# Moving the normalisation after attention behind the next job's eviction, with three staging tiles, and giving the rotary temporaries one buffer each

## The chip, the cores and the metric

The program runs on the 8 cores of one Trainium2 chip, each core with its own share of the tokens and no exchange between cores. The metric is the device time in microseconds of the slowest core. A core has TensorE (PE, with its weight loads PEld), VectorE (DVE), ScalarE (ACT), GpSimd (POOL) and SyncE (SP, here only for DMA).

## What is computed

One layer of a trunk with two head groups, sandwich norms and adaLN modulation. Only the attention half touches this change:

```python
def diff_attention(q, k, v, lam):
    ...
        s = jnp.einsum('bqhmd,bkhmd->bhmqk', qblk, k).astype(jnp.float32) * scale
        p = jax.nn.softmax(s, axis=-1)
        a = p[:, :, 0] - lam * p[:, :, 1]
        return jnp.einsum('bhqk,bkhe->bqhe', a.astype(v.dtype), v)
...
q = axial_rope(q); k = axial_rope(k)
o = diff_attention(q, k_all, v_all, lam)
att = rms_norm(o, g_subln) * (1.0 - lam_init) * jax.nn.silu(g_att)
out = jnp.concatenate([att, lru], axis=-1) @ w_out
```

There are 8 heads with two softmax maps each (64 columns per map), values 128 wide, 4096 latent tokens of which a core owns 2048 queries, 512 cached context keys, and 512 prompt tokens per core in two sequences of 256 that attend only to themselves.

## The kernel before

The kernel is a recorded program. Each helper (`mm`, `tr` on PE, `act` on ACT, `dve`, `pool`, `dma`) appends an operation to one list with the names it reads and writes, and `Prog.add` derives the waits from these names: a writer waits for the last writer and for all readers of the same name since. Each engine then runs its own operations strictly in the order in which the list was written, and waits on semaphores. So a name stands for a buffer, and the order of the Python code is the order of every queue. Because all instructions go through the helpers, the profile shows one line per helper: L243 is `mm`, L247 `tr`, L251 `act`, L257 `dve` and `pool`.

The attention stage runs over 8 heads. Within a head the work comes in this order:

1. **Rotary groups** (lines 541 to 565). 12 groups `gi` of 512 columns, 8 of keys and 4 of queries. A group is 8 matmuls of 128x512 into bank `pb`, a copy to `qb` on ACT, a product with the cosine on DVE into `rt1`, one matmul with a permutation matrix into bank `pb+1`, a product with the sine on DVE into `rt2`, and an addition of `rt1` and `rt2` on POOL. The last two steps are `rope_finish`, which is called for group `gi-1` after the 8 matmuls of group `gi`. So DVE's order is sine of `gi-1`, cosine of `gi`, sine of `gi`, and so on. `rt1` and `rt2` have two buffers each, by parity of the group.
2. **The drain** (lines 566 to 567): what the attention of the previous head left in its list `pending` is run here: `part2` and `part3` of its last three jobs.
3. **Values and gates** (the v stage, from line 568), then the prompt projections.
4. **Attention jobs** (`attention_jobs`): jobs 0 to 3 have 512 queries and 36 key tiles each, jobs 4 and 5 are the two prompt sequences with 256 queries and 2 key tiles. Per key tile: two score matmuls, one exponential on ACT, and 8 (or 4) matmuls with the values into regions of banks 4 to 6; the scores are written two tiles ahead.

When the last tile of a job is done, `finish` (line 476) evicts the regions from PSUM to `avs` with two or three copies on DVE, then, still on DVE, takes reciprocals of the denominators, scales and combines the two maps, and sums the squares into `ssj`; 12 instructions for a 512-query job, 8 for a prompt job. The later steps are put on `pending`: `part2` (two small activations on ACT, logarithm and exponential, that turn the sum of squares into a factor) is due 8 tiles later and `part3` (gating on DVE, transposes on PE into bank 7, a copy on DVE, a DMA to `mix_d`) 11 tiles later. After each tile the loop runs entries from the front of this list:

```python
            while pending and pending[0][0] <= idx:
                pending.pop(0)[1]()
```

Only the front entry is looked at. Job 3 is followed by only 4 prompt tiles, so its `part2` and `part3`, and everything behind them in the list, are left over for the drain of the next head. After head 7 the drain runs at once, and a fence (all engines wait for all) leads into the RG-LRU stage, which is followed by the output projection.

Of the kernel before, what the change touches and what calls it, by code (L numbers as in the profile page):

```python
# [187 lines left out]
def build_program():  # L188
# [70 lines left out]
    def dve(name, reads, writes, *args, **kw):  # L259
        veng("vector", name, reads, writes, *args, **kw)  # L260

    def pool(name, reads, writes, *args, **kw):
        veng("gpsimd", name, reads, writes, *args, **kw)
# [11 lines left out]
    nlam = ar.alloc([2], F32)  # L275
# [8 lines left out]
    cosT = ar.alloc([T_S], F32)  # L284
    sinT = ar.alloc([T_S], F32)
# [87 lines left out]
    for g in range(9):  # L373
        j = 0 if g < 8 else 1
        pb = (g % 2) * 4
        for i in range(4):
# [7 lines left out]
            for kc in range(8):  # L384
                b_ = pb + kc // 2
                tr(bank_bf(b_)[:, (kc % 2) * 512 + i * 128:(kc % 2) * 512 + (i + 1) * 128], xn[i][:, kc * 128:(kc + 1) * 128],
                   [("xn", i)], [("ps", b_)])
        for kc in range(8):
            b_ = pb + kc // 2
# [14 lines left out]
    kT = ar.alloc([512 + T_S], BF16)  # L404
    qT = ar.alloc([T_OWN], BF16)
# [6 lines left out]
    nk_st = ar.alloc([4, 128], F32)  # L412
    nv_st = ar.alloc([4, 128], F32)
    Et = [ar.alloc([2, 512], BF16) for _ in range(3)]
    rt1 = [ar.alloc([512], F32) for _ in range(2)]
    qb = [ar.alloc([512], BF16) for _ in range(2)]
    rt2 = [ar.alloc([512], F32) for _ in range(2)]
    o_all = ar.alloc([20, 128], F32)
    o1 = ar.alloc([4, 128], F32)
    rden = ar.alloc([8], F32)  # L420
    avs = ar.alloc([8, 129], F32)
    ssj = ar.alloc([3, 4], F32)
    att_b = ar.alloc([12, 128], BF16)
    mixo = [ar.alloc([512], BF16) for _ in range(3)]
# [12 lines left out]
    def attention_jobs(jobs, h):  # L437
        items = []
        for ji, jb in enumerate(jobs):
            for kt in range(len(jb[0])):  # L440
                items.append((ji, kt))

        def region(r):
            return bank(4 + r // 3)[:, (r % 3) * 129:(r % 3) * 129 + 129]

        def issue_S(idx):
            ji, kt = items[idx]
            kT_tiles, v_tiles, q_ap, nq, o_tile0, rd_extra = jobs[ji]
            ss_ = idx % 2
            es = idx % 3  # L450
            ka, kkey = kT_tiles[kt]
            for m in range(2):
                mm(bank(2 * ss_ + m)[:, 0:nq], ka[m * 64:(m + 1) * 64, :], q_ap[m * 64:(m + 1) * 64, :], True, True,
                   [kkey] + rd_extra, [("ps", 2 * ss_ + m)])
            if nq == 512:
                act(Et[es].rearrange("p a b -> p (a b)"), psum[:, 2 * ss_:2 * ss_ + 2, :].rearrange("p a b -> p (a b)"), AF.Exp,
                    [("ps", 2 * ss_), ("ps", 2 * ss_ + 1)], [("E", es)], scale=0.125)
            else:
                act(Et[es][:, :, 0:nq], psum[:, 2 * ss_:2 * ss_ + 2, 0:nq], AF.Exp, [("ps", 2 * ss_), ("ps", 2 * ss_ + 1)], [("E", es)], scale=0.125)

        def issue_AV(idx):
            ji, kt = items[idx]
            kT_tiles, v_tiles, q_ap, nq, o_tile0, rd_extra = jobs[ji]
            nqs = nq // 128
            nkt = len(kT_tiles)
            es = idx % 3
            va, vkey = v_tiles[kt]
            for m in range(2):
                for qs in range(nqs):
                    r = m * nqs + qs  # L470
                    mm(region(r), Et[es][:, m, qs * 128:(qs + 1) * 128], va, (kt == 0 and r % 3 == 0), kt == nkt - 1,
                       [("E", es), vkey], [("ps", 4 + r // 3)], skip=True)
            if kt == nkt - 1:
                finish(ji)

        def finish(ji):
            kT_tiles, v_tiles, q_ap, nq, o_tile0, rd_extra = jobs[ji]
            nqs = nq // 128
            nreg = 2 * nqs
            nb = (nreg + 2) // 3  # L480
            for b_ in range(nb):
                n_in = min(3, nreg - 3 * b_)
                dve("tensor_copy", [("ps", 4 + b_)], ["avs"], avs[:, 3 * b_:3 * b_ + n_in, :].rearrange("p a b -> p (a b)"),
                    bank(4 + b_)[:, 0:n_in * 129])
            dve("reciprocal", ["avs"], ["rden"], rden[:, 0:nreg], avs[:, 0:nreg, 128])
            dve("tensor_scalar", ["rden", "nlam"], ["rden"], rden[:, nqs:nreg], rden[:, nqs:nreg], nlam[:, 0:1], None, ALU.mult)
            for qs in range(nqs):
                r1, r2 = qs, nqs + qs
                dve("tensor_scalar", ["avs", "rden"], ["o1"], o1[:, qs, :], avs[:, r1, 0:128], rden[:, r1:r1 + 1], None, ALU.mult)
                dve("scalar_tensor_tensor", ["avs", "rden", "o1"], [("o", o_tile0 + qs)], o_all[:, o_tile0 + qs, :],  # L490
                    avs[:, r2, 0:128], rden[:, r2:r2 + 1], o1[:, qs, :], ALU.mult, ALU.add)
            sl = ji % 3
            okk = [("o", o_tile0 + qs) for qs in range(nqs)]
            dve("tensor_tensor", okk + ["o1"], ["o1"], o1[:, 0:nqs, :], o_all[:, o_tile0:o_tile0 + nqs, :], o_all[:, o_tile0:o_tile0 + nqs, :], ALU.mult)
            dve("tensor_reduce", ["o1"], [("ssj", sl)], ssj[:, sl, 0:nqs], o1[:, 0:nqs, :], AX.X, ALU.add)

            def part2():
                act(ssj[:, sl, 0:nqs], ssj[:, sl, 0:nqs], AF.Ln, [("ssj", sl)], [("ssj", sl)], scale=1.0 / 128, bias=EPS)
                act(ssj[:, sl, 0:nqs], ssj[:, sl, 0:nqs], AF.Exp, [("ssj", sl)], [("ssj", sl)], scale=-0.5)

            def part3():
                for qs in range(nqs):
                    t_ = o_tile0 + qs
                    dve("scalar_tensor_tensor", [("o", t_), ("ssj", sl), ("gatt", t_ // 4)], [("att", sl)], att_b[:, sl * 4 + qs, :], o_all[:, t_, :],
                        ssj[:, sl, qs:qs + 1], gatt[:, t_, :], ALU.mult, ALU.mult)
                for qs in range(nqs):
                    tr(bank_bf(7)[:, qs * 128:(qs + 1) * 128], att_b[:, sl * 4 + qs, :], [("att", sl)], [("ps", 7)])
                dve("tensor_copy", [("ps", 7)], [("mixo", sl)], mixo[sl][:, 0:nq], bank_bf(7)[:, 0:nq])
                dma("sync", mix_d[h * 128:(h + 1) * 128, o_tile0 * 128:o_tile0 * 128 + nq], mixo[sl][:, 0:nq], [("mixo", sl)], [], ("mixo", sl))

            pending.append([cur[0] + 8, part2])
            pending.append([cur[0] + 11, part3])

        pending = []
        cur = [0]
        n = len(items)
        issue_S(0)
        if n > 1:
            issue_S(1)
        for idx in range(n):  # L520
            cur[0] = idx
            if idx + 2 < n:
                issue_S(idx + 2)
            issue_AV(idx)
            while pending and pending[0][0] <= idx:
                pending.pop(0)[1]()
        return pending

    pend_prev = [[]]
    for h in range(8):  # L530
# [10 lines left out]
        def rope_finish(gi):  # L541
            isq = gi >= 8
            g = gi - 8 if isq else gi
            pb = (gi % 2) * 2
            s_ = gi % 2
            mm(bank(pb + 1), pmat, qb[s_], True, True, [("qb", s_), "pmat"], [("ps", pb + 1)])
            dve("tensor_tensor", [("ps", pb + 1), "sinT"], [("rt2", s_)], rt2[s_], bank(pb + 1), sinT[:, g * 512:(g + 1) * 512], ALU.mult)
            if isq:
                pool("tensor_tensor", [("rt1", s_), ("rt2", s_)], [("qT", g)], qT[:, g * 512:(g + 1) * 512], rt1[s_], rt2[s_], ALU.add)
            else:  # L550
                pool("tensor_tensor", [("rt1", s_), ("rt2", s_)], [("kT", g)], kT[:, 512 + g * 512:512 + (g + 1) * 512], rt1[s_], rt2[s_], ALU.add)

        for gi in range(12):
            isq = gi >= 8
            g = gi - 8 if isq else gi
            c0 = 0 if isq else 128
            pb = (gi % 2) * 2
            s_ = gi % 2
            for kc in range(8):
                mm(bank(pb), w[:, kc, c0:c0 + 128], hT[:, kc, g * 512:(g + 1) * 512], kc == 0, kc == 7, [wk, ("hT", g)], [("ps", pb)])  # L560
            if gi >= 1:
                rope_finish(gi - 1)
            act(qb[s_], bank(pb), AF.Copy, [("ps", pb)], [("qb", s_)])
            dve("tensor_tensor", [("ps", pb), "cosT"], [("rt1", s_)], rt1[s_], bank(pb), cosT[:, g * 512:(g + 1) * 512], ALU.mult)
        rope_finish(11)
        while pend_prev[0]:
            pend_prev[0].pop(0)[1]()
# [1 line left out]
        for i0 in range(0, 16, 2):  # L569
            pb = (i0 // 2) % PBMOD  # L570
# [10 lines left out]
        for i0 in range(16, 32, 4):  # L581
            pb = (i0 // 4) % 4
# [13 lines left out]
        for i in range(4):  # L596
            pb = 2 + i % 2
# [388 lines left out]
```

How the kernel before makes its waits and increments, by code:

```python
                def run(eng):  # L131
                    waited = {}
                    for op in per_eng[ename]:
                        for d in op.deps:
                            k = ("dma", d.dma_key) if d.is_dma else ("eng", d.eng)
                            if waited.get(k, 0) >= d.ordinal:
                                continue
                            waited[k] = d.ordinal
                            eng.wait_ge(sems[k], d.ordinal)
                        ins = op.fn(eng)
                        if op.signal:
                            k = ("dma", op.dma_key) if op.is_dma else ("eng", op.eng)
                            ins.then_inc(sems[k], 16 if op.is_dma else 1)
                    for k, v in cnt.items():
                        if k[0] == "dma" and dma_owner.get(k[1]) == ename and waited.get(k, 0) < v:
                            eng.wait_ge(sems[k], v)
```

## Time and profile before

| | |
|---|---|
| median of 3 runs | 2898.6 us (2898.49 to 2901.09) |
| profiled execution, its own time | 2899.17 us |
| span of its slowest core (core 6) | 2897.6 us; all cores 2891.0 to 2897.6 us |
| busy share of the span | PE 75%, ACT 60%, DVE 38%, POOL 16% |
| mean granted TensorE clock | 0.878 on core 6 |

The span is what the trace covers; some 1.6 us lie around it. Stages on core 6: set-up, norms and transposes to about 175 us, the 8 attention heads to about 1950 us (some 220 us each), RG-LRU to about 2700 us, the output projection to the end. Busy shares are averages over these stages. The granted clock is the share of full speed that the throttle gave TensorE: 1.00 is 2.4 GHz, 0.50 is 1.2 GHz.

### The profile page before, as it was taken

The numbers are of one execution on the slowest core, as the hardware profiler recorded it, in microseconds if no ns is written. First come the engines' busy times: TensorE is split into PE (matmuls) and PEld (weight loads), VectorE is DVE, ScalarE is ACT, GpSimd is POOL, SyncE is SP. The second block draws the span as 40 slices with busy tenths as digits, with TensorE's granted clock in tenths as the row PEclk, the third lists the DMA queues.
The fourth block names the chain that finished last, engine by engine and source line by source line (L and its number), as shares of the span: only waits on it lengthen the run. The fifth ranks groups of instructions, "written<-read, shape, count | busy, mean of one in ns | idle before, by whom it ended". The sixth has DMA issues, their size and how long they took to land.

```text
span 2897.6 us, 50437 instructions; the slowest of 8 cores (2891.0 to 2897.6 us)
## 1 busy us (share of the span) xinstructions
PE 2173.7 (75%) x17872; PEld 1239.4 (43%) x17872; DVE 1101.0 (38%) x2053; ACT 1747.6 (60%) x2385; POOL 458.7 (16%) x390
## 2 busy tenths in 40 slices
PE   1369979979979979989988988966654575554297
PEld 0236546546546546546546545532221222211143
DVE  1642242242241241241242242233666766666111
ACT  1627947946946955955955964964556565565011
POOL 2021021021021021021011011001222222222143
PEclk9779999989989999999999999987766777766599
DMA  9811001001001001001000000002000000000586
GB/s 208 232 33 25 7 7 25 7 7 25 7 6 26 5 5 29 5 5 29 5 5 14 5 5 12 5 9 27 17 17 0 17 17 17 17 8 2 118 216 184
DMA packets 105189, 102.13 MB, mean 35 GB/s; under 512 B 53744, under 2 KB 89840, under 8 KB 104432
## 3 DMA queue, kind: packets, MB, share of 16 engines
q0 software_dynamic: 44800, 45.13, 9.2%
q1 hardware_dynamic: 60144, 53.78, 6.6%
q8 instruction: 149, 2.44, 0.3%
q14 instruction: 96, 0.79, 0.1%
HBM read 98.91 MB, written 26.23 MB: 43 GB/s over the span
## 4 chain that ended last, share of the span: by engine, by line
PE 58%; ACT 14%; DVE 11%; issue 10%; DMA 5%; POOL 1%; DVEq 0%; ACTq 0%; POOLq 0%; SPq 0%
PE psum L243 56%; ACT arena L251 12%; DVE arena L257 11%; DMA arena<-w_ada 2%; PE psum L247 2%; ACT L251 1%; DMA arena<-w_out 1%; DMA arena<-mix_d 1%; ACT arena L253 1%; DVEq L139 0%; POOL arena L257 0%; DMA arena<-w_lru 0%; DMA arena<-ck 0%; ACTq L139 0%; POOL arena L267 0%
## 5 line engine op out<-in xcount | busy, mean ns | idle before, releaser
L243 PE MATMUL psum<-arena 128*128 128x129 bf16 (+6 forms) x17392 | 2120.1, 282 | 574.0 <-DVE arena L257 308.5
L243 PEld LDWEIGHTS psum<-arena 128*128 128x128 bf16 (+1 forms) x17392 | 1198.3, 99 | 1491.0 <-issue 1024.1
L251 ACT ACTIVATE arena<-psum 128x1024 bf16<-128x1024 f32 (+5 forms) x1568 | 1271.3, 931 | 574.9 <-PE psum L243 449.1
L257 POOL TENSOR_TENSOR arena<-arena 128x512 bf16<-128x512 f32 (+5 forms) x276 | 383.9, 1394 | 987.4 <-DVE arena L257 585.4
L257 DVE COPY arena<-psum 128x387 f32<-128x387 f32 (+5 forms) x248 | 100.2, 415 | 876.9 <-PE psum L243 813.8
L257 DVE SCALAR_TENSOR_TENSOR arena<-arena 128x128 bf16<-128x128 f32 (+6 forms) x473 | 261.9, 556 | 257.1 <-ACT arena L251 179.0
L251 ACT ACTIVATE arena<-arena 128x512 f32<-128x512 f32 (+6 forms) x364 | 186.0, 529 | 91.4 <-DVE arena L257 68.2
L251 ACT ACT_TABLE_LOAD x67 | 86.0, 1283 | 234.4 <-PE psum L243 145.8
L251 ACT ACTIVATE arena<-psum,arena 128x512 f32<-128x512 f32 (+2 forms) x274 | 162.4, 629 | 64.4 <-PE psum L243 34.6
L257 DVE TENSOR_TENSOR arena<-psum,arena 128x512 f32<-128x512 f32 (+2 forms) x201 | 127.3, 673 | 117.2 <-PE psum L243 112.1
L247 PE MATMUL psum<-arena 128*128 128x128 bf16 x480 | 60.4, 287 | 137.2 <-DVE arena L257 117.2
L257 DVE TENSOR_TENSOR_SCAN arena<-arena 128x1024 f32<-128x1024 f32 (+2 forms) x72 | 132.5, 1868 | 5.6 <-DVE arena L257 1.6
L253 ACT ACTIVATE arena<-psum 128x1024 bf16<-128x1024 f32 x20 | 20.5, 1024 | 173.3 <-PE psum L243 173.3
L257 DVE TENSOR_SCALAR arena<-arena 128x128 f32<-128x128 f32 (+6 forms) x323 | 106.4, 330 | 39.4 <-DVE arena L257 5.5
L267 POOL DMA_DIRECT2D arena<-cv x8 | 6.0, 749 | 718.1 <-PE psum L243 718.1
L257 DVE SCALAR_TENSOR_TENSOR arena<-arena,psum 128x256 f32<-128x256 f32 (+2 forms) x136 | 63.0, 468 | 143.0 <-ACT arena L251 143.0
L257 DVE TENSOR_TENSOR arena<-arena 128x256 f32<-128x256 f32 (+3 forms) x139 | 102.1, 754 | 27.5 <-ACT arena L251 21.5
L247 PEld LDWEIGHTS psum<-arena 128*128 128x128 bf16 x480 | 42.1, 127 | 153.9 <-issue 152.0
L257 DVE TENSOR_SCALAR arena<-psum,arena 128x512 f32<-128x512 f32 (+2 forms) x134 | 84.2, 628 | 29.3 <-ACT arena L251 17.4
L257 DVE RECIPROCAL arena<-arena 128x1 f32<-128x1 f32 (+2 forms) x104 | 18.3, 176 | 166.4 <-ACT arena L251 161.0
L257 DVE CAST arena<-psum 128x256 bf16<-128x256 f32 (+1 forms) x72 | 32.6, 453 | 106.7 <-PE psum L243 106.1
L269 POOL DMA_DIRECT2D nk<-arena x8 | 6.3, 794 | 303.9 <-DVE arena L257 303.9
(25 smaller groups left out, 203.9 us busy)
## 6 DMA issues: line engine op xcount, KB each, us to landing
arena<-xs SPq DMA_DIRECT2D x48, 512.0 KB, 6.7
arena<-mix_d SPq DMA_DIRECT2D x20, 512.0 KB, 6.8
arena<-w_att POOLq DMA_DIRECT2D x8, 1024.0 KB, 11.4
y_s<-arena POOLq DMA_DIRECT2D x16, 512.0 KB, 6.1
arena<-w_ada POOLq DMA_DIRECT2D x12, 512.0 KB, 32.0
mix_d<-arena SPq DMA_DIRECT2D x40, 128.0 KB, 1.7
arena<-xp SPq DMA_DIRECT2D x8, 512.0 KB, 4.6
arena<-w_lru POOLq DMA_DIRECT2D x8, 512.0 KB, 7.7
```

Of the source, the lines that this page charges most:

```text
L243: P.add("tensor", lambda e: e.matmul(out, lhsT=lhsT, rhs=rhs, start=start, stop=stop, skip_group_check=skip), reads, writes)
L247: P.add("tensor", lambda e: e.transpose(out=out, in_=in_, identity=ident), list(reads) + ["ident"], writes)
L251: P.add("scalar", lambda e: e.activation(out=out, in_=in_, func=func, scale=scale, bias=bias), reads, writes)
L253: P.add("scalar", lambda e: e.activation(out=out, in_=in_, func=func, scale=scale, bias=bias, accum_out=accum), reads, writes)
L257: P.add(eng, lambda e: getattr(e, name)(*args, **kw), reads, writes)
L267: P.add(eng, lambda e: e.dma_start(out=out, in_=in_, max_dma_last_dim=4096), reads, writes, dma_key=key)
L269: P.add(eng, lambda e: e.dma_start(out=out, in_=in_), reads, writes, dma_key=key)
```

## The change

Three things are changed. The tile `avs` and the reciprocals `rden` get three buffers, one per job modulo 3. All of `finish` but the eviction copies goes into a new entry `part1b` on `pending`, due 2 tiles later, ahead of `part2` and `part3`. The rotary temporaries `rt1` and `rt2` get one buffer each, and one name, so that the waits follow the single buffer.

```diff
-    rt1 = [ar.alloc([512], F32) for _ in range(2)]
+    rt1_ = ar.alloc([512], F32)
+    rt1 = [rt1_, rt1_]
...
-    rt2 = [ar.alloc([512], F32) for _ in range(2)]
+    rt2_ = ar.alloc([512], F32)
+    rt2 = [rt2_, rt2_]
...
-    rden = ar.alloc([8], F32)
-    avs = ar.alloc([8, 129], F32)
+    rden = ar.alloc([3, 8], F32)
+    avs = [ar.alloc([8, 129], F32) for _ in range(3)]
...
             nb = (nreg + 2) // 3
+            sl = ji % 3
+            av_ = avs[sl]
+            rd_ = rden[:, sl, :]
             for b_ in range(nb):
                 n_in = min(3, nreg - 3 * b_)
-                dve("tensor_copy", [("ps", 4 + b_)], ["avs"], ...
+                dve("tensor_copy", [("ps", 4 + b_)], [("avs", sl)], ...
-            dve("reciprocal", ["avs"], ["rden"], ...
...
+            def part1b():
+                dve("reciprocal", [("avs", sl)], [("rden", sl)], ...
...
+            pending.append([cur[0] + 2, part1b])
             pending.append([cur[0] + 8, part2])
             pending.append([cur[0] + 11, part3])
...
-            dve("tensor_tensor", [("ps", pb + 1), "sinT"], [("rt2", s_)], rt2[s_], ...
+            dve("tensor_tensor", [("ps", pb + 1), "sinT"], ["rt2"], rt2[s_], ...
...
-                pool("tensor_tensor", [("rt1", s_), ("rt2", s_)], [("qT", g)], ...
+                pool("tensor_tensor", ["rt1", "rt2"], [("qT", g)], ...
...
-            dve("tensor_tensor", [("ps", pb), "cosT"], [("rt1", s_)], rt1[s_], ...
+            dve("tensor_tensor", [("ps", pb), "cosT"], ["rt1"], rt1[s_], ...
```

No instruction is added or removed, and the orders of PE, ACT, POOL and SP are the same. DVE's order changes at two places.

The first is the end of a head's attention on DVE, shown here for the first head. Before: the last two instructions of job 3's normalisation (128x512, 128x4), then the eviction of job 4 (copies of 387 and 129 columns) and the beginning of job 4's normalisation.

```order
L257 TENSOR_TENSOR arena<-arena 128x512
L257 TENSOR_REDUCE arena<-arena 128x4
L257 COPY arena<-psum 128x387
L257 COPY arena<-psum 128x129
L257 RECIPROCAL arena<-arena 128x4
L257 TENSOR_SCALAR arena<-arena 128x2
```

With the change: the eviction of job 3 (three copies), the eviction of job 4, and only then the normalisation of job 3.

```order
L257 COPY arena<-psum 128x387 x2
L257 COPY arena<-psum 128x258
L257 COPY arena<-psum 128x387
L257 COPY arena<-psum 128x129
L257 RECIPROCAL arena<-arena 128x8
L257 TENSOR_SCALAR arena<-arena 128x4
```

So job 4's eviction moves ahead of job 3's normalisation, and job 4's own normalisation is no longer here.

The second place is the drain on DVE, after the rotary groups of the next head (24 products, two per group). Before: the gating of jobs 3, 4 and 5 (4, 2 and 2 instructions), each with the copy of its transposes.

```order
L257 TENSOR_TENSOR arena<-psum,arena 128x512 x24
L257 SCALAR_TENSOR_TENSOR arena<-arena 128x128 x4
L257 COPY arena<-psum 128x512
L257 SCALAR_TENSOR_TENSOR arena<-arena 128x128 x2
L257 COPY arena<-psum 128x256
L257 SCALAR_TENSOR_TENSOR arena<-arena 128x128 x2
L257 COPY arena<-psum 128x256
```

With the change, from the gating of job 3 to the copy of job 4:

```order
L257 SCALAR_TENSOR_TENSOR arena<-arena 128x128 x4
L257 COPY arena<-psum 128x512
L257 RECIPROCAL arena<-arena 128x4
L257 TENSOR_SCALAR arena<-arena 128x2
L257 TENSOR_SCALAR arena<-arena 128x128
L257 SCALAR_TENSOR_TENSOR arena<-arena 128x128
L257 TENSOR_SCALAR arena<-arena 128x128
L257 SCALAR_TENSOR_TENSOR arena<-arena 128x128
L257 TENSOR_TENSOR arena<-arena 128x256
L257 TENSOR_REDUCE arena<-arena 128x2
L257 SCALAR_TENSOR_TENSOR arena<-arena 128x128 x2
L257 COPY arena<-psum 128x256
```

The 8 instructions of job 4's normalisation now stand between the copy of job 3 and the gating of job 4; those of job 5 stand likewise before the gating of job 5.

The third place keeps its order and changes its waits: the first rotary products on DVE of a head, cosine 0, sine 0, cosine 1, sine 1, cosine 2 (`s_gpsimd` is POOL's semaphore). Before:

```order
L257 TENSOR_TENSOR arena<-psum,arena 128x512 [waits s_tensor,s_scalar]
L257 TENSOR_TENSOR arena<-psum,arena 128x512 [waits s_tensor]
L257 TENSOR_TENSOR arena<-psum,arena 128x512 [waits s_scalar]
L257 TENSOR_TENSOR arena<-psum,arena 128x512 [waits s_tensor]
L257 TENSOR_TENSOR arena<-psum,arena 128x512 [waits s_vector,s_gpsimd,s_scalar]
```

With the change:

```order
L257 TENSOR_TENSOR arena<-psum,arena 128x512 [waits s_tensor,s_scalar]
L257 TENSOR_TENSOR arena<-psum,arena 128x512 [waits s_tensor]
L257 TENSOR_TENSOR arena<-psum,arena 128x512 [waits s_vector,s_gpsimd,s_scalar]
L257 TENSOR_TENSOR arena<-psum,arena 128x512 [waits s_vector,s_tensor]
L257 TENSOR_TENSOR arena<-psum,arena 128x512 [waits s_gpsimd,s_scalar,s_vector]
```

Before, cosine 2 is the first to wait for POOL, and waits for the addition of group 0, two groups back. With one buffer cosine 1 waits for the addition of group 0, cosine 2 for that of group 1, and so on: one group back.

## Rows read from the trace of the kernel before

**Rows 1.** The page, section 4: the chain that ended last, by engine.
```profile
PE 58%; ACT 14%; DVE 11%; issue 10%; DMA 5%; POOL 1%; DVEq 0%; ACTq 0%; POOLq 0%; SPq 0%
```

**Rows 2.** Stretches around the end of head 1: us, busy and count per engine, clock, DMA.
```profile
600.00:620.00 20.00, 10.72 (x79) 5.82 (x77) 13.83 (x38) 5.36 (x9) 0.00 (x0) 0.83 0.00 1
620.00:641.00 21.00, 19.70 (x91) 8.62 (x89) 13.96 (x23) 6.85 (x16) 13.34 (x11) 1.00 0.01 1
641.00:648.00 7.00, 1.14 (x9) 0.69 (x10) 4.55 (x11) 0.02 (x1) 1.87 (x2) 0.54 0.08 25
```

**Rows 3.** Timeline of DVE, end of head 1 to head 2: start, us, instruction, idle before.
```profile
602.81 1.76 DVE L257 COPY arena<-psum 128x387 f32<-128x387 f32 x3 [21.88 <-PE psum L243]
...
610.11 0.95 DVE L257 COPY arena<-psum 128x387 f32<-128x387 f32 x2
...
614.01 0.42 DVE L257 TENSOR_REDUCE arena<-arena 128x2 f32<-128x256 f32 x1
614.34 0.95 DVE L257 COPY arena<-psum 128x387 f32<-128x387 f32 x2
...
618.24 0.42 DVE L257 TENSOR_REDUCE arena<-arena 128x2 f32<-128x256 f32 x1
...
618.91 1.88 DVE L257 TENSOR_TENSOR arena<-psum,arena 128x512 f32<-128x512 f32 x3
```

**Rows 4.** Timeline of PE, the same stretch.
```profile
604.18 0.77 PE L243 MATMUL psum<-arena 128*128 128x129 bf16 x7 [0.34 <-DVE arena L257]
610.80 1.11 PE L243 MATMUL psum<-arena 128*128 128x129 bf16 x8 [5.86 <-DVE arena L257]
```

**Rows 5.** Timeline of DVE and, below, PE after the rotary groups of head 2.
```profile
641.30 2.63 DVE L257 SCALAR_TENSOR_TENSOR arena<-arena 128x128 bf16<-128x128 f32 x4
...
647.82 0.37 PE L247 MATMUL psum<-arena 128*128 128x128 bf16 x2 [1.33 <-DVE arena L257]
```

**Rows 6.** Timeline of DVE: last reduction of a 512-query job, head 7.
```profile
1933.51 0.69 DVE L257 TENSOR_REDUCE arena<-arena 128x4 f32<-128x512 f32 x1
```

**Rows 7.** Timeline of ACT: the two activations that follow it.
```profile
1934.29 0.50 ACT L251 ACTIVATE arena<-arena 128x4 f32<-128x4 f32 x2 [4.92 <-DVE arena L257]
```

**Rows 8.** Timeline of all engines, head 1: activations and the gating that follows.
```profile
577.42 0.56 ACT L251 ACTIVATE arena<-arena 128x4 f32<-128x4 f32 x2
...
578.08 1.72 DVE L257 SCALAR_TENSOR_TENSOR arena<-arena 128x128 bf16<-128x128 f32 x4 [2.27 <-ACT arena L251]
```

**Rows 9.** Timeline of DVE: one rotary group of head 2.
```profile
625.90 1.29 DVE L257 TENSOR_TENSOR arena<-psum,arena 128x512 f32<-128x512 f32 x2 [0.65 <-PE psum L243]
```

**Rows 10.** Timeline of POOL: rotary additions of head 2, then first and last of head 6.
```profile
620.40 1.26 POOL L257 TENSOR_TENSOR arena<-arena 128x512 bf16<-128x512 f32 x1 [45.80 <-DVE arena L257]
...
626.79 1.27 POOL L257 TENSOR_TENSOR arena<-arena 128x512 bf16<-128x512 f32 x1 [0.73 <-DVE arena L257]
...
640.33 2.54 POOL L257 TENSOR_TENSOR arena<-arena 128x512 bf16<-128x512 f32 x2 [0.68 <-DVE arena L257]
...
1501.19 1.26 POOL L257 TENSOR_TENSOR arena<-arena 128x512 bf16<-128x512 f32 x1 [45.93 <-DVE arena L257]
...
1523.11 2.53 POOL L257 TENSOR_TENSOR arena<-arena 128x512 bf16<-128x512 f32 x2 [0.91 <-DVE arena L257]
```

**Rows 11.** Timeline of POOL, RG-LRU stage: an addition that DVE waits for.
```profile
2238.88 5.27 POOL L257 TENSOR_TENSOR arena<-arena 128x256 f32<-128x256 f32 x2 [0.86 <-ACT arena L251]
```

**Rows 12.** Timeline of DVE, RG-LRU stage: the instruction released by it.
```profile
2244.32 2.29 DVE L257 SCALAR_TENSOR_TENSOR arena<-arena 128x2048 bf16<-128x2048 f32 x1 [4.55 <-POOL arena L257]
```

**Rows 13.** Stretches with TensorE partly busy, columns as in rows 2.
```profile
2180.00:2184.00 4.00, 1.34 (x4) 0.42 (x5) 2.27 (x4) 3.81 (x7) 1.81 (x2) 1.00 0.00 0
2184.00:2188.00 4.00, 4.00 (x12) 1.50 (x11) 1.99 (x3) 3.79 (x7) 1.96 (x3) 0.57 0.00 0
...
2740.00:2744.00 4.00, 4.00 (x11) 1.46 (x10) 0.00 (x0) 0.00 (x0) 0.00 (x0) 0.50 0.00 0
...
2760.00:2764.00 4.00, 2.42 (x12) 1.15 (x13) 1.45 (x2) 0.96 (x3) 1.04 (x1) 1.00 1.01 243
```

More of the change, by code:

```diff
@@ L480, in finish @@
             nb = (nreg + 2) // 3
+            sl = ji % 3
+            av_ = avs[sl]
+            rd_ = rden[:, sl, :]
             for b_ in range(nb):
                 n_in = min(3, nreg - 3 * b_)
-                dve("tensor_copy", [("ps", 4 + b_)], ["avs"], avs[:, 3 * b_:3 * b_ + n_in, :].rearrange("p a b -> p (a b)"),
+                dve("tensor_copy", [("ps", 4 + b_)], [("avs", sl)], av_[:, 3 * b_:3 * b_ + n_in, :].rearrange("p a b -> p (a b)"),
                     bank(4 + b_)[:, 0:n_in * 129])
-            dve("reciprocal", ["avs"], ["rden"], rden[:, 0:nreg], avs[:, 0:nreg, 128])
@@ L486, in finish @@
[L486 to L491, printed above, removed]
@@ L492, in finish @@
-            sl = ji % 3
-            okk = [("o", o_tile0 + qs) for qs in range(nqs)]
-            dve("tensor_tensor", okk + ["o1"], ["o1"], o1[:, 0:nqs, :], o_all[:, o_tile0:o_tile0 + nqs, :], o_all[:, o_tile0:o_tile0 + nqs, :], ALU.mult)
-            dve("tensor_reduce", ["o1"], [("ssj", sl)], ssj[:, sl, 0:nqs], o1[:, 0:nqs, :], AX.X, ALU.add)
+            okk = [("o", o_tile0 + qs) for qs in range(nqs)]
+            def part1b():
+                dve("reciprocal", [("avs", sl)], [("rden", sl)], rd_[:, 0:nreg], av_[:, 0:nreg, 128])
+                dve("tensor_scalar", [("rden", sl), "nlam"], [("rden", sl)], rd_[:, nqs:nreg], rd_[:, nqs:nreg], nlam[:, 0:1], None, ALU.mult)
+                for qs in range(nqs):
+                    r1, r2 = qs, nqs + qs
+                    dve("tensor_scalar", [("avs", sl), ("rden", sl)], ["o1"], o1[:, qs, :], av_[:, r1, 0:128], rd_[:, r1:r1 + 1], None, ALU.mult)
+                    dve("scalar_tensor_tensor", [("avs", sl), ("rden", sl), "o1"], [("o", o_tile0 + qs)], o_all[:, o_tile0 + qs, :],
+                        av_[:, r2, 0:128], rd_[:, r2:r2 + 1], o1[:, qs, :], ALU.mult, ALU.add)
+                dve("tensor_tensor", okk + ["o1"], ["o1"], o1[:, 0:nqs, :], o_all[:, o_tile0:o_tile0 + nqs, :], o_all[:, o_tile0:o_tile0 + nqs, :], ALU.mult)
+                dve("tensor_reduce", ["o1"], [("ssj", sl)], ssj[:, sl, 0:nqs], o1[:, 0:nqs, :], AX.X, ALU.add)
@@ L546, in rope_finish @@
             mm(bank(pb + 1), pmat, qb[s_], True, True, [("qb", s_), "pmat"], [("ps", pb + 1)])
-            dve("tensor_tensor", [("ps", pb + 1), "sinT"], [("rt2", s_)], rt2[s_], bank(pb + 1), sinT[:, g * 512:(g + 1) * 512], ALU.mult)
+            dve("tensor_tensor", [("ps", pb + 1), "sinT"], ["rt2"], rt2[s_], bank(pb + 1), sinT[:, g * 512:(g + 1) * 512], ALU.mult)
             if isq:
-                pool("tensor_tensor", [("rt1", s_), ("rt2", s_)], [("qT", g)], qT[:, g * 512:(g + 1) * 512], rt1[s_], rt2[s_], ALU.add)
+                pool("tensor_tensor", ["rt1", "rt2"], [("qT", g)], qT[:, g * 512:(g + 1) * 512], rt1[s_], rt2[s_], ALU.add)
             else:
-                pool("tensor_tensor", [("rt1", s_), ("rt2", s_)], [("kT", g)], kT[:, 512 + g * 512:512 + (g + 1) * 512], rt1[s_], rt2[s_], ALU.add)
+                pool("tensor_tensor", ["rt1", "rt2"], [("kT", g)], kT[:, 512 + g * 512:512 + (g + 1) * 512], rt1[s_], rt2[s_], ALU.add)
         for gi in range(12):
@@ L563, in build_program @@
             act(qb[s_], bank(pb), AF.Copy, [("ps", pb)], [("qb", s_)])
-            dve("tensor_tensor", [("ps", pb), "cosT"], [("rt1", s_)], rt1[s_], bank(pb), cosT[:, g * 512:(g + 1) * 512], ALU.mult)
+            dve("tensor_tensor", [("ps", pb), "cosT"], ["rt1"], rt1[s_], bank(pb), cosT[:, g * 512:(g + 1) * 512], ALU.mult)
         rope_finish(11)
```

## The prediction

> **What bounds the kernel now.** I read the chain that ended last first. TensorE carries 58% of it, VectorE 11%, GpSimd 1% [rows 1]: GpSimd's 16% busy costs almost nothing today. Then I cut the passage from one head to the next into stretches, because the change lies only there [rows 2]. In the 20 us around the end of head 1's attention VectorE is busy for 13.83 us and TensorE for 10.72; in the rotary groups that follow TensorE is busy for 19.70 of 21 us at clock 1.00 (2.4 GHz); in the drain behind them TensorE has 1.14 of 7 us. So TensorE sets the pace in the rotary groups, and waits for VectorE before and after them.
>
> VectorE's timeline shows the first of these two waits [rows 3]. Job 3's copies start at 602.81, job 4's only at 610.11, behind job 3's normalisation. TensorE has finished job 4 at 604.95 and waits 5.86 us for that eviction [rows 4]. At every other job end the next job has 36 key tiles and VectorE is otherwise idle (the 21.88 us before 602.81 [rows 3]); the copies come first there already, so deferring what follows them gains nothing. `part2` is due 6 tiles after `part1b` there, so nobody waits longer either.
>
> **The change, part by part.**
>
> *Job 4's eviction earlier (a gain).* Job 3's copies end at 602.81 + 1.76 = 604.57. Job 4's can start when TensorE is done, 604.95, plus about 0.1 for the signal: 605.05. They take 0.95, to 606.00. Then comes job 3's normalisation, which takes 610.11 - 604.57 = 5.54, to 611.54; job 5's copies, 0.95, to 612.49 (TensorE has long finished job 5: it needs 1.11 after job 4's eviction [rows 4]); and 0.25 later, as now between the last reduction's end at 618.66 and 618.91, the first cosine product: 612.74 instead of 618.91 [rows 3]. The next head's rotary groups start **6.17 us earlier**.
>
> *Two normalisations in the drain (a loss).* Job 4's and job 5's `part1b` do not run at their due time: the list is served from the front, job 3's `part2` is due 8 tiles on, and only 4 tiles are left. So they stand in the next head's drain, between the gatings. All there is serial: gating on VectorE, transposes on TensorE, copy on VectorE, next job; and the v stage's matmuls stand behind the last transposes in TensorE's queue, which today end at 647.82 + 0.37 [rows 5]. Nothing covers the drain. One normalisation takes from the end of the copies (610.11 + 0.95 = 611.06) to the end of its reduction (614.43) 3.37 us [rows 3]. Behind it the two activations of `part2`, which today run long before, come onto the path: reduction end 1934.20 to start 1934.29 is 0.09 [rows 6, 7], 0.50 for the pair [rows 7], and 0.10 from their end at 577.98 to the gating at 578.08 [rows 8]. Together 0.69. Two jobs cost 2 x (3.37 + 0.69) = **8.12 us**.
>
> The two together are +1.95 at the end of a head. It happens 8 times (after head 7 the drain follows at once, and the next stage waits for all engines): **+15.6 us**.
>
> *One buffer for `rt1` and `rt2` (a loss).* The cosine of group `gi` overwrites what the addition of `gi-1` reads on GpSimd, and that addition needs the sine of `gi-1`, which stands just ahead on VectorE. So cosine, sine, addition become a ring. Its steps: cosine to sine 0.59 (three products back to back take 1.88 [rows 3], two 1.29 [rows 9]); sine start to addition start 0.89, from 625.90 [rows 9] to 626.79 [rows 10]; the addition 1.27 [rows 10]; its end to the release of VectorE 0.17, from 2244.15 [rows 11] to 2244.32 [rows 12], the nearest row in which VectorE waits for GpSimd. The trace has no such wait in the rotary groups. The sum is **2.92 us a group**.
>
> TensorE needs less than that. Its 8 matmuls of group `gi+1` wait for the cosine of `gi-1` to free the bank, one ring ahead, and the sine waits for the permutation of its group; at today's pace of some 1.93 us for 9 matmuls (21.2 us for 11 groups, next) this is ready in time. Today the 12 additions of head 2 start from 620.40 to 641.60 (the second of the pair at 640.33), 21.2 us for 11 steps; head 6, whose first groups run slow, takes 23.2 [rows 10]. Five further heads are within 0.2 us of head 2, head 4 is like head 6: 6 x 21.2 + 2 x 23.2 = 173.6. With the ring 8 x 11 x 2.92 = 257.0. **+83.4 us**. The cover that goes is the second buffer: it hid GpSimd's 1.27 us and both hand-overs beside TensorE.
>
> The Trainium skill (GPSIMD Engine Reference, section "Elementwise — side-by-side cycle accounting") gives a two-input addition on GpSimd some 2.6 cycles an element, as an estimate 1.11 us for 512 at 1.2 GHz. By that figure the ring would be 2.76 and the forecast 14 us lower; this trace has 1.27 us, and that is used.
>
> *Buffers of `avs`, `rden`*: three tiles instead of one cost nothing, since no instruction is added and no earlier reader stood in the way on another engine.
>
> **Sum.** 15.6 + 83.4 = +99.0 us. Against the profiled execution: 2899.17 + 99.0 = 2998.2. Its time lies 0.6 above the median of 2898.6, so the median should be **2998 us** (+3.4%).
>
> *Bounds.* GpSimd's release could come with the end of the addition (0 instead of 0.17): -15 us. The gating of job 3 takes 2.63 beside GpSimd's last additions [rows 5] and 1.72 without [rows 8]; with only one addition left beside it, it could lose up to 0.9 in 7 drains: -6. Both give 2977. Above, hand-overs of 0.3 in place of 0.17 give +11; more than that only the clock gives, below.
>
> **Rivals.**
>
> *The clock falls in the rotary groups.* They would use TensorE for some 1.93 of 2.92 us, about two thirds, where now it is nearly full. In the RG-LRU stage, after 4 us with 1.34 busy, the clock went to 0.57 in the next 4 [rows 13]; but a stretch with 2.42 of 4 busy kept 1.00 [rows 13], and the gaps here are about 1 us each. At 0.50 (1.2 GHz) a 4 us stretch holds 11 matmuls of 512 columns [rows 13] where today's pace holds some 18, so 9 take some 3.9 us and TensorE becomes the bound. If all groups ran so: 8 x 11 x (3.9 - 2.92) = +86, 3084 us; if half did, 3041. The Trainium skill (TensorE: Matmul & The Clock Gate, section "Why this matters for your kernels") warns of long idle gaps between bursts of matmuls, not short ones; by it this rival does not happen. No run here shows twelve such groups in a row. Chance 0.13.
>
> *The wait for GpSimd binds less than it seems*, because the profile's spans on GpSimd are rough. At today's pace only the ends of heads remain: 2914 us. Against it: an addition's end and the start it releases are 0.17 apart in [rows 11, 12]. Chance 0.04.
>
> *Not slower: VectorE's slack takes everything.* In a rotary group VectorE is idle for 0.65 us [rows 9]. If the late normalisations fitted into such gaps ahead of the drain, and the ring did not bind, the 6.17 us at 7 passages would stay: 2855 us. It decides where ring and drain together add less than 6.17 us a head, so a group of at most 2.0 us even with the drain free. Against it: VectorE's order is fixed and puts the normalisations behind the 24 products, so the drain alone adds 8.12. Chance 0.03.
>
> **How the numbers follow.** The forecast has 0.80. The range runs from its lower bound of 2977 to half the low-clock rival, 3041, which leaves out the far part of that rival, the 0.07 of the last two and little of the forecast itself. About 0.2% (6 us) is what a measurement of this kernel can tell from no change. All cases but the last are slower by more than that; of its 0.03, 0.02 go to faster and 0.01 to no change.
>
> **What would show it.** In the changed profile: at a head's end TensorE waits some 0.8 us, not 5.86, for job 4's eviction; additions on GpSimd start 2.9 us apart in all 12 groups, with VectorE waiting for GpSimd in between; TensorE's gap between the rotary groups and the v stage grows by about 8 us; the granted clock stays 1.00 in the groups. A pace near 1.93 would refute the ring; one near 3.9 with a clock of 0.50 would make the first rival right; a head's end that gains with no growth of the drain would refute my reading of the list.

## The result and the profile after

| | before | after |
|---|---|---|
| median | 2900.86 us (10 runs) | 3002.52 us (10 runs) |
| ratio, 95% interval | | 1.0352 [1.0339, 1.0366] |
| profiled execution, its own time | 2899.17 us | 3000.19 us |
| span of its slowest core | 2897.6 us (core 6) | 2998.7 us (core 5) |
| mean granted TensorE clock, that core | 0.878 | 0.876 |

The change makes the kernel 3.5% slower; the span grows by 101.1 us. (Where a ratio below differs from that of the medians beside it, runs with a disturbed die are in the medians and not in the ratio.)

The first line of the chain that ended last (shares of the span by engine), which answers to [rows 1]:

```profile
PE 53%; ACT 14%; DVE 12%; issue 12%; DMA 5%; POOL 4%; DVEq 1%; ACTq 0%; POOLq 0%; SPq 0%
```

GpSimd has gone from 1% to 4% of the chain with the same additions as before. VectorE's waits for GpSimd in total (waiting line, what it waited for: us in total, times, longest):

```profile
DVE arena L257 <- POOL arena L257: 190.1, 111, 4.6
```

Before, this was 48.1 us in 24 waits: 87 more waits, about one for each of the 88 steps between rotary groups (8 heads, 11 steps each).

GpSimd's timeline of the kernel after, in head 2 (start us, busy us, then the group, and in brackets the idle time ahead and who ended it), which answers to [rows 10]:

```profile
638.40 1.26 POOL L257 TENSOR_TENSOR arena<-arena 128x512 bf16<-128x512 f32 x1 [39.72 <-DVE arena L257]
641.32 1.27 POOL L257 TENSOR_TENSOR arena<-arena 128x512 bf16<-128x512 f32 x1 [1.66 <-DVE arena L257]
...
670.51 1.26 POOL L257 TENSOR_TENSOR arena<-arena 128x512 bf16<-128x512 f32 x1 [1.60 <-DVE arena L257]
```

The additions start some 2.92 us apart (638.40 to 641.32), 32.1 us for the 11 steps of the head against 21.2 before. Each waits some 1.7 us for VectorE. VectorE's timeline from the end of head 1's attention to the drain in head 2, which answers to [rows 3, 5, 9]:

```profile
626.89 0.56 DVE L257 COPY arena<-psum 128x387 f32<-128x387 f32 x1 [21.88 <-PE psum L243]
...
629.15 0.56 DVE L257 COPY arena<-psum 128x387 f32<-128x387 f32 x1 [0.36 <-PE psum L243]
...
630.09 0.20 DVE L257 RECIPROCAL arena<-arena 128x8 f32<-128x8 f32 x1
...
636.85 1.28 DVE L257 TENSOR_TENSOR arena<-psum,arena 128x512 f32<-128x512 f32 x2
639.77 1.29 DVE L257 TENSOR_TENSOR arena<-psum,arena 128x512 f32<-128x512 f32 x2 [1.64 <-POOL arena L257]
...
669.02 1.29 DVE L257 TENSOR_TENSOR arena<-psum,arena 128x512 f32<-128x512 f32 x2 [1.57 <-POOL arena L257]
670.23 2.60 DVE L257 SCALAR_TENSOR_TENSOR arena<-arena 128x128 bf16<-128x128 f32 x4
673.67 0.42 DVE L257 COPY arena<-psum 128x512 bf16<-128x512 bf16 x1 [0.84 <-PE psum L247]
674.01 0.17 DVE L257 RECIPROCAL arena<-arena 128x4 f32<-128x4 f32 x1
...
676.85 0.42 DVE L257 TENSOR_REDUCE arena<-arena 128x2 f32<-128x256 f32 x1
677.96 0.81 DVE L257 SCALAR_TENSOR_TENSOR arena<-arena 128x128 bf16<-128x128 f32 x2 [0.69 <-ACT arena L251]
```

Three things are to be seen. Job 4's copies (629.15) now start right behind job 3's and ahead of job 3's reciprocals (630.09). Before each pair of products VectorE stands 1.6 us for GpSimd: a wait in the rotary groups that the trace of before did not have. And between the gatings of job 3 and job 4 now lies job 4's normalisation (674.01 to 677.27), then 0.69 us of waiting for ScalarE's two activations.

TensorE in the same stretch, which answers to [rows 4, 5]:

```profile
629.97 1.07 PE L243 MATMUL psum<-arena 128*128 128x129 bf16 x8 [0.87 <-DVE arena L257]
...
640.60 2.10 PE L243 MATMUL psum<-arena 128*128 128x512 bf16 x9 [0.82 <-DVE arena L257]
643.60 2.10 PE L243 MATMUL psum<-arena 128*128 128x512 bf16 x9 [0.89 <-DVE arena L257]
...
672.98 0.59 PE L247 MATMUL psum<-arena 128*128 128x128 bf16 x4 [5.75 <-DVE arena L257]
678.91 0.37 PE L247 MATMUL psum<-arena 128*128 128x128 bf16 x2 [5.35 <-DVE arena L257]
684.76 0.37 PE L247 MATMUL psum<-arena 128*128 128x128 bf16 x2 [5.48 <-DVE arena L257]
```

The wait for job 4's eviction is 0.87 us instead of 5.86. In each rotary group TensorE now stands 0.8 to 0.9 us, and in the drain it stands three times for more than 5 us. The windows of that stretch (start:end, length, busy and count of PE, PEld, DVE, ACT, POOL, then the granted clock, the DMA share and GB/s) answer to [rows 2, 13]:

```profile
640.00:644.00 4.00, 2.51 (x11) 1.03 (x12) 2.29 (x4) 0.86 (x2) 1.27 (x1) 1.00 0.00 0
664.00:668.00 4.00, 2.48 (x10) 0.90 (x10) 1.81 (x3) 0.90 (x3) 1.61 (x2) 1.00 0.00 0
```

TensorE is busy for about two thirds and keeps the granted clock of 1.00 (2.4 GHz) to the end. Heads 1, 3, 4, 5 and 6 begin otherwise; two windows of head 1:

```profile
404.00:408.00 4.00, 3.85 (x11) 1.44 (x12) 1.29 (x2) 0.35 (x1) 1.26 (x1) 0.57 0.00 0
408.00:412.00 4.00, 2.69 (x13) 1.09 (x12) 1.98 (x3) 0.84 (x2) 1.36 (x2) 1.00 0.00 0
```

The first group there runs at 0.57, with TensorE full, and the rest at 1.00. In heads 3 to 6 the clock also goes down to some 0.5 (1.2 GHz) for about one group and comes back; before, this happened in heads 4 and 6 (head 6 is in [rows 10]).

### The profile page after: what moved, and what is told of

The parts are those of the page before. It is cut to its first block, busy times and chain, and to the rows that moved or that the text cites. A ratio compares the mean times of both kernels' runs of the same rounds, so it can differ in the third digit from the quotient of the medians.

```text
span 2998.7 us, 50437 instructions; the slowest of 8 cores (2991.9 to 2998.7 us)
## 1 busy us (share of the span) xinstructions
PE 2185.2 (73%) x17872; PEld 1233.3 (41%) x17872; DVE 1099.9 (37%) x2053; ACT 1749.9 (58%) x2385; POOL 458.9 (15%) x390
## 4 chain that ended last, share of the span: by engine, by line
PE 53%; ACT 14%; DVE 12%; issue 12%; DMA 5%; POOL 4%; DVEq 1%; ACTq 0%; POOLq 0%; SPq 0%
PE psum L243 51%; DVE arena L257 12%; ACT arena L251 12%; POOL arena L257 3%; DMA arena<-w_ada 2%; PE psum L247 1%; ACT L251 1%; DMA arena<-w_out 1%; DMA arena<-mix_d 1%; DVEq L139 1%; ACT arena L253 0%; DMA arena<-ck 0%; ACTq L139 0%; DMA arena<-w_lru 0%; POOL arena L267 0%
## 5 line engine op out<-in xcount | busy, mean ns | idle before, releaser
L257 DVE SCALAR_TENSOR_TENSOR arena<-arena 128x128 bf16<-128x128 f32 (+5 forms) x473 | 261.2, 555 | 267.5 <-ACT arena L251 190.4
L257 DVE TENSOR_TENSOR arena<-arena 128x256 f32<-128x256 f32 (+3 forms) x139 | 102.1, 754 | 27.2 <-ACT arena L251 21.2
## 6 DMA issues: line engine op xcount, KB each, us to landing
arena<-w_att POOLq DMA_DIRECT2D x8, 1024.0 KB, 11.1
```

The lines of the kernel that those rows point to most:

```text
L257: P.add(eng, lambda e: getattr(e, name)(*args, **kw), reads, writes)
```

## The experiments

"Rotary time" is the time from a head's first addition on GpSimd to its last, summed over the 8 heads: 173.2 us before, 260.2 after. Changes in us are the ratio less one, times 2900.

**One buffer for both temporaries, without the deferral.** The theory (the ring costs nearly all) against the rival (the deferral does).

```diff
-    rt1 = [ar.alloc([512], F32) for _ in range(2)]
+    rt1_ = ar.alloc([512], F32)
+    rt1 = [rt1_, rt1_]
...
-    rt2 = [ar.alloc([512], F32) for _ in range(2)]
+    rt2_ = ar.alloc([512], F32)
+    rt2 = [rt2_, rt2_]
...
-dve("tensor_tensor", [("ps", pb), "cosT"], [("rt1", s_)], rt1[s_], ...
+dve("tensor_tensor", [("ps", pb), "cosT"], ["rt1"], rt1[s_], ...
```

(the names in `rope_finish` likewise.)

> Only the rotary temporaries get one buffer each; the end of attention is as before. My theory (cosine, sine and addition form a ring of 2.92 us): additions 2.9 us apart, about +83 us, ratio 1.029, TensorE's 5.86 us wait for job 4's eviction unchanged. Rival (the cost of the change lies in the drain and the staging tiles): 1.000 to 1.005.

Measured 1.0302 [1.0282, 1.0321], +88 us; rotary time 259.6. GpSimd, and TensorE at job 4's eviction, in this kernel:

```profile
656.72 1.26 POOL L257 TENSOR_TENSOR arena<-arena 128x512 bf16<-128x512 f32 x1 [1.60 <-DVE arena L257]
659.64 1.27 POOL L257 TENSOR_TENSOR arena<-arena 128x512 bf16<-128x512 f32 x1 [1.66 <-DVE arena L257]
```

```profile
637.98 1.07 PE L243 MATMUL psum<-arena 128*128 128x129 bf16 x8 [6.39 <-DVE arena L257]
```

The same 2.92 us a group, while the wait at the head's end is still there (6.39 us, before 5.86). The single buffers alone give 88 of the 102 us, and the rotary time accounts for them (+86.4).

**Only `rt1` single.** Does one of the two close the ring, or each half of it?

> Only rt1 (cosine product) gets one buffer, rt2 keeps two. My theory: the cosine's wait for the addition closes the ring by itself, so the whole cost remains, +83 us, ratio 1.029. Rival (each buffer carries its part of the cost): about +42 us, 1.014.

Measured 1.0248 [1.0231, 1.0264], +72 us; rotary time 253.5 (+80.3). GpSimd in this kernel:

```profile
418.76 1.27 POOL L257 TENSOR_TENSOR arena<-arena 128x512 bf16<-128x512 f32 x1 [1.67 <-DVE arena L257]
421.70 1.27 POOL L257 TENSOR_TENSOR arena<-arena 128x512 bf16<-128x512 f32 x1 [1.67 <-DVE arena L257]
```

2.94 us a group here, 2.88 in the mean of the 88 steps: the cosine's buffer alone closes the long ring, as the order on VectorE says (the sine of a group stands right behind the cosine that has to wait).

**Only `rt2` single.** Here the ring has no cosine in it: sine, addition, hand-over.

> Only rt2 (sine product) gets one buffer, rt1 keeps two. My theory: the cosine no longer waits, the ring is sine, addition, sine, 0.89 + 1.27 + 0.17 = 2.33 us a group, 8 x 11 x 2.33 = 205 against 173.6, so +31 us, ratio 1.011. Rivals: any wait for GpSimd costs the same (+83, 1.029), or half of it (+42, 1.014).

Measured 1.0086 [1.0072, 1.0100], +25 us; rotary time 205.9 (+32.7). GpSimd and VectorE:

```profile
412.83 1.27 POOL L257 TENSOR_TENSOR arena<-arena 128x512 bf16<-128x512 f32 x1 [1.07 <-DVE arena L257]
415.10 1.27 POOL L257 TENSOR_TENSOR arena<-arena 128x512 bf16<-128x512 f32 x1 [1.00 <-DVE arena L257]
```

```profile
414.21 1.29 DVE L257 TENSOR_TENSOR arena<-psum,arena 128x512 f32<-128x512 f32 x2 [0.98 <-POOL arena L257]
```

The pace is 2.27 us (412.83 to 415.10; 2.34 in the mean of the 88 steps): the addition's 1.27, then 0.11 from its end (414.10) to the sine's start (414.21) and 0.89 from there to the next addition. So a ring's length is the sum of its work and its hand-overs, and `rt1` adds the step from cosine to sine. By the ratio, both kernels with one single buffer came out some 8 us shorter than their rotary time says (their profiled spans, +75.1 and +27.8 us, some 5). That remainder lies outside the rotary groups and was not settled.

**The deferral alone.** The temporaries keep two buffers; to make room, the staging tiles of jobs 4 and 5 have 4 rows instead of 8, which is all that these jobs use.

```diff
+    rden = ar.alloc([3, 8], F32)
+    avs = [ar.alloc([n_, 129], F32) for n_ in (8, 4, 4)]
...
+            va_ = max(0, ji - 3)
+            av_ = avs[va_]
...
+            pending.append([cur[0] + 2, part1b])
```

> Only the deferral, rt1 and rt2 keep two buffers; the staging tiles of jobs 4 and 5 are half size and jobs 0 to 3 share one, so that all fits. My theory: rotary groups start 6.2 us earlier, the drain grows by 8.1 us, +1.95 a head, about +16 us, ratio 1.0054. Rival (the deferral works as the due times say, jobs 4 and 5 are normalised before the next head): -49 us, 0.983.

Measured 1.0037 [1.0023, 1.0051], +11 us; rotary time 178.2. VectorE and TensorE of this kernel:

```profile
387.06 0.56 DVE L257 COPY arena<-psum 128x387 f32<-128x387 f32 x1 [21.89 <-PE psum L243]
...
396.82 1.88 DVE L257 TENSOR_TENSOR arena<-psum,arena 128x512 f32<-128x512 f32 x3
```

```profile
433.62 0.37 PE L247 MATMUL psum<-arena 128*128 128x128 bf16 x2 [5.29 <-DVE arena L257]
```

From the first copy to the first cosine it takes 9.76 us instead of the 16.10 of [rows 3], 6.34 earlier; from the last sine's end (419.33) to the last transposes 14.29 instead of 6.44, 7.85 later. Deferral by itself loses, as forecast, 5 us less than forecast. The two halves of the change add up: 88 + 11 = 99 of the 102 us.

One thing moved that the edit does not touch: the rotary time is 5.0 us longer. TensorE's last wait ahead of the groups in heads 1 and 4, and the windows behind it:

```profile
397.64 19.62 PE L243 MATMUL psum<-arena 128*128 128x512 bf16 x88 [2.82 <-DVE arena L257]
...
1061.04 21.27 PE L243 MATMUL psum<-arena 128*128 128x512 bf16 x88 [2.82 <-DVE arena L257]
```

```profile
399.00:401.00 2.00, 2.00 (x11) 0.92 (x10) 1.15 (x2) 0.60 (x1) 0.81 (x2) 1.00 0.00 0
1062.00:1064.00 2.00, 2.00 (x6) 0.64 (x5) 0.09 (x1) 0.00 (x0) 0.97 (x1) 0.50 0.00 0
```

Behind the same wait of 2.82 us the granted clock is 1.00 in head 1 and 0.50 in head 4. Heads 3 to 7 all begin so and take 22.8 to 23.2 us; before, only heads 4 and 6 did.

**The deferral with the leftovers run at the end of the attention.** This takes the two normalisations out of the drain and puts them back ahead of the rotary groups.

```diff
+        for e_ in list(pending):
+            if e_[1].__name__ == "part1b":
+                pending.remove(e_)
+                e_[1]()
         return pending
```

> As e2_defer, but the normalisations that are left over are taken out of the list at the end of a head's attention and run there, before the next head's rotary groups. My theory: VectorE does the same work ahead of the rotary groups as before, only in another order, so the early eviction gains nothing by itself: drain as before, rotary groups start about 0.5 us later, 0 to +5 us, ratio 1.000 to 1.002. Rival (TensorE's 5.86 us wait is itself worth its length): -41 us, 0.986.

Measured 1.0052 [1.0023, 1.0081], +15 us: outside the forecast. The order did what was meant: from the first copy to the first cosine 16.23 us (before 16.10), and a drain as before. But the rotary time was 184.3, 23.2 to 24.0 us in heads 1 to 7. TensorE at the first rotary groups of heads 1 and 2, and the windows around that of head 1:

```profile
397.73 21.60 PE L243 MATMUL psum<-arena 128*128 128x512 bf16 x90 [7.54 <-DVE arena L257]
...
619.38 21.71 PE L243 MATMUL psum<-arena 128*128 128x512 bf16 x90 [9.23 <-DVE arena L257]
```

```profile
393.00:397.00 4.00, 0.00 (x0) 0.00 (x0) 3.19 (x11) 0.00 (x0) 0.00 (x0) 0.75 0.00 0
397.00:401.00 4.00, 3.27 (x8) 1.17 (x9) 1.78 (x3) 0.00 (x0) 1.26 (x1) 0.50 0.00 0
401.00:405.00 4.00, 4.00 (x18) 1.74 (x17) 2.39 (x4) 1.19 (x2) 1.48 (x2) 0.89 0.00 0
```

Before, TensorE's wait in this passage came in two pieces, 5.86 us [rows 4] and 2.69 us, here ahead of head 2:

```profile
619.73 19.59 PE L243 MATMUL psum<-arena 128*128 128x512 bf16 x90 [2.69 <-DVE arena L257]
```

Now it is one piece right ahead of the groups, 7.54 us in head 1 and 9.2 to 9.6 in heads 2 to 7. In all seven heads the first group then runs at the granted clock 0.50 (1.2 GHz), and the groups are slow until it is back: 184.3 - 173.2 = 11.1 us, more than the 9.0 by which the profiled span grew. So the loss lies in the groups at the low clock. That the joined wait is what lowers it is not shown: heads 4 and 6 of the kernel before begin slow behind the wait in two pieces, and five heads of the deferral alone behind one of some 2.8 us.

**The late normalisations spread over the rotary groups.** If the loss is that they stand where nothing covers them, they should be free between the products, where VectorE is idle for 0.65 us a group [rows 9]. The gating, transposes and copies of jobs 3 to 5 go between the steps of the v stage.

```diff
+            if ji >= 3:
+                late.append((chunks, part2, part3a, part3b))
...
             dve("tensor_tensor", [("ps", pb), "cosT"], [("rt1", s_)], rt1[s_], ...
+            while nrun[0] < (len(chunks_) * (gi + 1)) // 12:
+                chunks_[nrun[0]]()
+                nrun[0] += 1
...
+            hooks = {0: [prev[0][2]], 4: [prev[0][3], prev[1][2]], 6: [prev[2][2]], 8: [prev[1][3]], 10: [prev[2][3]]}
```

> Two buffers for rt1 and rt2. The normalisations of jobs 3, 4 and 5 run in pieces between the products of the next head's rotary groups, their gating, transposes and copies in the v stage. My theory: rotary groups start some 9.7 us earlier; 12.1 us of normalisation meet 12 x 0.65 = 7.8 us of slack, so the groups last some 4.3 us longer; the drain of 7.5 us is hidden: -12.9 us at each of 7 passages, -90 us, 2810 us, ratio 0.969. If the short pieces with their waits fill VectorE more than their busy time: -50 us, 0.983. Rival (VectorE's serial work at a head's end has no cover anywhere): 0.995 to 1.005.

Measured 0.9849 [0.9815, 0.9883], -44 us: faster than before, though less than forecast. Three of the four runs took 2848.9 to 2854.0 us, which is the second case of the forecast (-50 us, short pieces that fill VectorE for longer than their busy time); the profiled one took 2873.93. The drain is mostly gone: from a head's last sine to the v stage's first copy it takes 4.2 us instead of 10.6. But a head's rotary time is 29.7 us instead of 21.2. VectorE in the rotary groups of head 2 of this kernel, and GpSimd beside it:

```profile
604.42 1.04 DVE L257 TENSOR_SCALAR arena<-arena 128x128 f32<-128x128 f32 x1
605.84 1.28 DVE L257 TENSOR_TENSOR arena<-psum,arena 128x512 f32<-128x512 f32 x2
...
611.18 0.29 DVE L257 TENSOR_SCALAR arena<-arena 128x128 f32<-128x128 f32 x1
...
613.04 1.50 DVE L257 TENSOR_TENSOR arena<-arena 128x512 f32<-128x512 f32 x1
```

```profile
604.12 1.26 POOL L257 TENSOR_TENSOR arena<-arena 128x512 bf16<-128x512 f32 x1 [36.93 <-DVE arena L257]
...
609.27 1.26 POOL L257 TENSOR_TENSOR arena<-arena 128x512 bf16<-128x512 f32 x1 [1.29 <-PE psum L243]
612.73 1.26 POOL L257 TENSOR_TENSOR arena<-arena 128x512 bf16<-128x512 f32 x1 [2.19 <-DVE arena L257]
```

A scaling of 128x128 takes 0.29 us when no addition runs (611.18; the addition ended at 610.53) and 1.04 when it starts 0.3 us behind one: it ends at 605.46, the addition at 605.38. The squares take 1.50 instead of 0.69. It is so throughout the attention stage of this kernel: the 42 scalings that overlap an addition took 0.97 to 1.27 us, the 118 others 0.29. So the pieces cost far more in the gaps than their length.

**The same with half of the pieces on ScalarE.** The first scaling and the sum of squares of jobs 3 to 5 become a Copy with a scale and a Square with a sum on ScalarE; on VectorE one instruction per 128 queries and the reciprocals are left.

```diff
-dve("tensor_scalar", [ak, rk], ["o1"], o1[:, qs, :], av_[:, r1, 0:128], rd_[:, r1:r1 + 1], None, ALU.mult)
+act(o1_, av_[:, r1, 0:128], AF.Copy, [ak, rk], [ok_], scale=rd_[:, r1:r1 + 1])
...
+act(o1[:, ok_[1], :], o_all[:, o_tile0 + qs, :], AF.Square, [("o", o_tile0 + qs)], [ok_, ("ssj", sl)], accum=ssj[:, sl, qs:qs + 1])
```

> As e4_spread, and of jobs 3 to 5 the first scaling and the sum of squares run on ScalarE instead of VectorE. My theory: VectorE's share falls to about 5.5 us and fits the slack of 7.8 us, the groups keep their length: 9.7 + 7.5 = 17 us at each of 7 passages, -120 us, 2780 us, ratio 0.959. If the hand-overs between ScalarE and VectorE hold the products up: as e4_spread or worse.

Measured 0.9689 [0.9670, 0.9707], median 2810.06 us, about -90 us: faster than both kernels. VectorE and TensorE of this kernel in head 1, and one window:

```profile
396.88 1.10 DVE L257 SCALAR_TENSOR_TENSOR arena<-arena 128x128 f32<-128x128 f32 x1
...
406.61 0.35 DVE L257 SCALAR_TENSOR_TENSOR arena<-arena 128x128 f32<-128x128 f32 x1 [0.67 <-ACT arena L251]
```

```profile
389.24 4.05 PE L243 MATMUL psum<-arena 128*128 128x512 bf16 x18
...
422.12 0.38 PE L247 MATMUL psum<-arena 128*128 128x128 bf16 x4 [1.21 <-DVE arena L257]
...
429.91 0.27 PE L247 MATMUL psum<-arena 128*128 128x128 bf16 x2 [1.89 <-DVE arena L257]
```

```profile
396.00:400.00 4.00, 3.73 (x18) 1.38 (x17) 4.00 (x6) 2.06 (x7) 2.48 (x2) 1.00 0.00 0
```

TensorE goes from the attention into the rotary groups with no wait (389.24), and of the drain's three waits for gatings two are left, 1.21 and 1.89 us. From the first cosine of head 1 to that of head 7 a head takes 207.0 us here, 220.4 before, 233.5 after. Where the 13.5 us a head against before come from, by the same rows of heads 1 to 6: 8.8 less from the gates to the next head's first cosine, 10.2 less from the last sine to the v stage's first copy (0.4 instead of 10.6), 2.1 more in the rotary groups, in which some pieces still run slow (396.88), and 3.4 more in the v stage, where TensorE waits for the gatings. The kernel stays 30 us short of its forecast, most of it by these last two. The 10.2 us are gained by the gatings and transposes that moved into the v stage; no run moves them alone, so what the deferral by itself is worth here is not separated.

## Why the prediction was right

The forecast was 2998 us, the median 3002.5; the sum forecast +99.0, the span grew by 101.1.

- **The ring, 2.92 us a group.** Measured 2.92, and by two kernels apart from the deferral. That it is hit to the hundredth is luck: from the start of the cosine to that of the addition it takes 1.55 us (639.77 to 641.32) where 0.59 + 0.89 = 1.48 was reckoned, and the release comes after 0.12 instead of 0.17. The rotary time grew by 87.0 us instead of 83.4: the sum took 2.92 for every step, but five heads begin with a step or two that TensorE paces at a low clock (head 1: 0.57 in the window from 404) and need up to 33.5 us instead of 32.1. The reading that the cosine's buffer alone closes it, which follows from VectorE's order, was shown by the kernel with `rt1` single.
- **Job 4's eviction, 6.17 us earlier.** Measured 6.14 (first copy to first cosine 9.96 against 16.10). TensorE's wait is 0.87, where "some 0.8" was forecast.
- **Two normalisations in the drain, +8.12 us.** Measured +8.01: from the last sine's end (670.31) to the last transposes (684.76) 14.45 against 6.44. One job takes 3.87 from the end of the copy (674.09) to the gating (677.96), where 4.06 was reckoned. So the list is served from its front, as read in the code, and the entry with the due time of 2 tiles runs some 40 us late.
- **The sum.** 87.0 + 8 x (8.01 - 6.14) = 102.0 us, against 101.1 in the span. Apart, the parts gave 88 and 11.
- **The bounds.** The gating of job 3 did not get faster beside one addition instead of two: 2.60 us, before 2.63 [rows 5]. VectorE's release lies 0.11 us behind the addition's end in the kernel with `rt2` single (414.10 to 414.21) and 0.12 in the changed one (639.66 to the 639.77 of the next product), inside the bounds of 0 and 0.3.
- **The rivals.** The clock did not fall for good: in five heads the first steps ran below 1.00, before in two, and from then on it was 1.00, with TensorE busy for about two thirds. The wait for GpSimd binds: VectorE waits for it 87 times more. VectorE's slack took nothing (the condition for this rival was reckoned too tight: 6.17 us over 11 steps allow a group of 1.93 + 0.56, some 2.5 us, not 2.0; the measured 2.92 is above both), since its order puts the late work behind the products; only the kernels that change this order gain.

What failed was in the experiments. The kernel with the leftovers at the end of the attention was to be at most 5 us slower than before; its forecast left out the granted clock, which was 0.50 in the first rotary group of heads 1 to 7. What lowered it stays open. And the pieces between the products were priced at their length from stretches in which GpSimd is idle.

## What to carry to other kernels

Before a double buffer between two engines is given up, add up the ring that one buffer closes: both engines' work and each hand-over, and compare it with the pace that the bounding engine sets now; an engine with 16% busy can become the bound so. Before work is deferred, ask what runs at its new place: in a list served only from its front a due time is no promise, and the place it falls to may be one that nothing covers. The same deferral, with two buffers kept for the temporaries and the drain moved into the v stage, gained 3% once its work stood beside TensorE's matmuls and part of it on an engine that had time there.

## What was not expected of the hardware

Three kinds of VectorE instructions between SBUF and SBUF took two to four times as long when they started beside an addition on GpSimd (in the rows above: a scaling 1.04 instead of 0.29, a combination of the two maps 1.10 instead of 0.35, the squares 1.50 instead of 0.69 us), and ended 0.1 to 0.5 us behind it. The rotary products, which read one input from PSUM, took 1.28 us for two with it or without it. Nor did every instruction between SBUF and SBUF suffer: with the pieces spread, the reductions of 128x512 took 0.67 us beside an addition and 0.69 without. The Trainium skill (SBUF — State Buffer, section "Who interferes with whom") has VectorE and GpSimd share a pair of ports that goes to one of them for a whole instruction, for a VectorE instruction with two SBUF inputs or in a two-port mode. The ends of the rows at 605.38 and 605.46 agree with that; no run here took the additions away to show it by itself.

Short waits in a regular pattern, 0.8 to 0.9 us in every 2.92, left the granted clock at 1.00 over 32 us (head 2 of the changed kernel). Behind one longer wait ahead of the rotary groups it differed: 2.82 us were followed by 1.00 in one head and by 0.50 in another, waits of 7.54 to 9.6 us by 0.50 in all seven heads, whose rotary groups took 1.6 us a head longer than before (11.5 over heads 1 to 7).
